# The third part of the values is signalled where it is finished, and TensorE waits for each bank where it uses it

### What does this kernel compute?

```
d = h @ w_dqkv; cq, ckv, kr = norm(d[:384]), norm(d[384:640]), rope(d[640:])
q = cq @ w_uq                          # per head 128 + 64
s = (q_nope . (ckv w_uk) + q_rope . kr) * SCALE
p = softmax(where(causal, s, NEG))
y = (p @ (ckv w_uv)) @ w_o             # ckv w_uv are the "values"
```

### Which lines change?

In the values of a pair, part 2 (third part, bank 2) used to have no signal of its own: VectorE waited for it through `bank_ready[2]`, which TensorE raised after the fourth part was finished. Now the semaphore `vx_ready` counts twice per pair, once after the third part and once after the fourth. `bank_ready[2]` is still raised by one after the fourth part. At the end of the projections TensorE used to wait until VectorE had copied all four parts; now it waits there for bank 1 alone, for banks 2 and 7 in front of the first transposes of unit 0, and for bank 0 in front of the first product with the values.

```diff
             def values(r, c):
                 if c < NC:
-                    dve.wait_ge(bank_ready[c], r * PAIR_SLOTS + G_PAIR + 5 + 1 + READY0[c])
+                    if c < NC - 1:
+                        dve.wait_ge(bank_ready[c], r * PAIR_SLOTS + G_PAIR + 5 + 1 + READY0[c])
+                    else:
+                        dve.wait_ge(vx_ready, 2 * r + 1)
...
-                    dve.wait_ge(vx_ready, r + 1)
+                    dve.wait_ge(vx_ready, 2 * r + 2)
...
                         if q == 1:
-                            if c == NC:
-                                ins.then_inc(vx_ready, 1)
-                            elif c < NC - 1:
-                                ins.then_inc(bank_ready[c], 1)
+                            ins.then_inc(bank_ready[c] if c < NC - 1 else vx_ready, 1)
...
-                pe.wait_ge(vx_ready, r + 1)
+                pe.wait_ge(vx_ready, 2 * r + 2)
                 pe.sem_inc(bank_ready[NC - 1], 1)
-                for c in range(NC):
-                    pe.wait_ge(bank_free[c], g + 6 + 1)
-                pe.wait_ge(vx_taken, r + 1)
+                pe.wait_ge(bank_free[1], g + 6 + 1)
...
                     pe.wait_ge(pn_ready, u0 + u + 1)
+                    if u == 0:
+                        pe.wait_ge(bank_free[2], r * PAIR_SLOTS + G_PAIR + 6 + 1)
+                        pe.wait_ge(vx_taken, r + 1)
...
                     pe.wait_ge(ol_ready, u0 + u + 2)
+                    if u == 0:
+                        pe.wait_ge(bank_free[0], r * PAIR_SLOTS + G_PAIR + 6 + 1)
```

### Where does the old version spend its time?

How to read it: one execution, slowest core, us unless ns; L and a number is a source line. 1 busy time by engine, 2 the same in 40 slices (tenths; PEclk the granted TensorE clock), 3 DMA queues, 4 the chain that set the end, 5 groups by cost and what they waited for, 6 DMA issues and landing times.

```text
span 3034.6 us, 56000 instructions
## 1 busy us (share of the span) xinstructions
PE 2945.9 (97%) x20989; PEld 2657.9 (88%) x20989; DVE 1042.6 (34%) x2212; ACT 630.3 (21%) x1426; POOL 1035.4 (34%) x1060
## 2 busy tenths in 40 slices
PE   6999999999999999999999999999999999999999
PEld 5899999879999999999885766767579999999999
DVE  4767867230010110202345455454561110111103
ACT  5121222141101101011533232232352001001014
POOL 3000002353333334335643332333254433343344
PEclk8999999999999999999999999999999999999999
DMA  7211111543234211111123213131231111111112
GB/s 266 85 43 44 43 43 44 186 147 115 72 104 124 68 51 43 54 41 42 52 95 93 86 58 101 45 104 47 88 119 42 40 50 48 42 49 42 55 39 80
DMA packets 310710, 226.84 MB, mean 75 GB/s; under 512 B 19203, under 2 KB 298614, under 8 KB 310150
## 3 DMA queue, kind: packets, MB, share of 16 engines
q1 hardware_dynamic: 294706, 206.24, 22.3%
q0 software_dynamic: 8192, 8.40, 1.0%
q10 hardware_dynamic: 7636, 9.88, 1.0%
HBM read 212.30 MB, written 12.17 MB: 74 GB/s over the span
## 4 chain that ended last, share of the span: by engine, by line
PE 92%; ACT 2%; DVE 2%; POOL 1%; SPq 1%; issue 1%; DMA 1%; POOLq 0%; PEldq 0%; ACTq 0%; DVEq 0%
PE bank L2170 24%; PE bank L2172 23%; PE bank L2171 23%; PE bank L2736 3%; PE bank L2658 2%; PE bank L2735 2%; PE bank L2679 2%; PE bank L2769 2%; PE bank L2289 1%; POOL hl L731 1%; PE bank L2438 1%; PE bank L2700 1%; PE bank L2410 1%; PE bank L2759 1%; PE bank L2455 1%
## 5 line engine op out<-in xcount | busy, mean ns | idle before, releaser
L2170 PE MATMUL bank<-hh,whi 128*128 128x344 f32 (+1 forms) x3468 | 1140.9, 329 | 38.8 <-POOL hl L731 14.3
L2171 PE MATMUL bank<-hl,whi 128*128 128x344 f32 (+1 forms) x3468 | 1114.9, 321 | 0.0
L2172 PE MATMUL bank<-hh,wlo 128*128 128x344 f32 (+1 forms) x3468 | 1114.6, 321 | 0.0
L2170 PEld LDWEIGHTS bank<-hh,whi 128*128 128x128 f32 x3468 | 656.8, 189 | 80.5 <-issue 28.1
L2171 PEld LDWEIGHTS bank<-hl,whi 128*128 128x128 f32 x3468 | 656.7, 189 | 2.4 <-issue 1.0
L2172 PEld LDWEIGHTS bank<-hh,wlo 128*128 128x128 f32 x3468 | 656.6, 189 | 0.5
L700 POOL CAST whi<-wst 128x1024 fp32r<-128x1024 f32 (+4 forms) x222 | 181.0, 815 | 1026.4 <-PE bank L2172 715.7
L702 POOL TENSOR_TENSOR wlo<-wst,whi 128x1024 fp32r<-128x1024 f32 (+4 forms) x222 | 400.4, 1804 | 17.8
L1827 DVE TENSOR_TENSOR atmp<-sil,bank 128x344 f32<-128x344 f32 x132 | 67.7, 513 | 938.5 <-PE bank L2172 924.4
L2170 PE MATMUL bank<-ahi,whi 128*128 128x344 f32 x1056 | 338.7, 321 | 0.0
L2171 PE MATMUL bank<-alo,whi 128*128 128x344 f32 x1056 | 337.4, 320 | 0.0
(11 more groups left out here) (337 smaller groups left out, 3000.5 us busy)
## 6 DMA issues: line engine op xcount, KB each, us to landing
wst<-in_w_gu SPq DMA_DIRECT2D x88, 512.0 KB
adaw<-in_w_ada SPq DMA_DIRECT2D x40, 1024.0 KB, 5.4
pk<-in_cache_ckv SPq DMA_DIRECT2D x256, 128.0 KB, 2.4
wst<-in_w_in_even SPq DMA_DIRECT2D x28, 512.0 KB
wst<-in_w_down SPq DMA_DIRECT2D x32, 384.0 KB
wst<-in_w_down SPq DMA_DIRECT2D x32, 320.0 KB
adae<-in_w_ada SPq DMA_DIRECT2D x4, 2048.0 KB, 16.1
pr<-in_cache_krope POOLq DMA_DIRECT2D x256, 32.0 KB, 2.1
```

What stands on the lines that cost most here:

```text
L2170: mm(out, wh_, xh_, start=start, stop=False)
L2171: mm(out, wh_, xl_, start=False, stop=False)
L2172: return mm(out, wl_, xh_, start=False, stop=stop)
```

### What were the times without the change?

| | before |
|---|---|
| time, median of 3 | 3036.09 us |
| profiled execution | 3036.69 us, span 3034.6 us |
| granted TensorE clock, mean of the span | 0.986 |
| TensorE (PE) busy | 2945.9 us, 97% |
| VectorE (DVE) busy | 1042.6 us, 34% |
| ScalarE (ACT) busy | 630.3 us, 21% |
| GpSimd (POOL) busy | 1035.4 us, 34% |
| chain that ended last | PE 92%, ACT 2%, DVE 2%, POOL 1% |

### What was predicted before the run?

TensorE was taken to bound the kernel where the change acts, standing still only between a pair's projections and its attention. The sum 3 x 1.25 + 0.85 = 4.6 us gave 3031.5 us, range 3029.6 to 3035.0.

### What happened to the run time?

Change in run time: -0.19%.

| | before | after |
|---|---|---|
| time, median of 13 runs | 3035.75 us | 3029.37 us |
| lowest and highest | 3031.74, 3039.53 us | 3024.28, 3034.84 us |
| ratio after / before | | 0.9981, 95% interval 0.9973 to 0.9990 |
| profiled execution | 3036.69 us, span 3034.6 us | 3033.32 us, span 3031.3 us |
| granted TensorE clock in that execution | 0.986 | 0.988 |

The change makes the kernel 0.19% faster, 5.8 us of 3036, with an interval of 3.0 to 8.2 us. Single executions of one kernel spread over 8 to 11 us, so only medians of many runs, or places in a trace, can be compared.

A forecast was written before the change was run, and what follows sets the result against it.

The forecast's parts named there:

- a band of 0.2%: Whole kernel: 0.15% faster, inside the band; chances: faster by more than that 0.13, within it 0.83, slower 0.04.
- The main cause: Between a pair's projections and attention: TensorE's standstill of about 1.7 us for VectorE's last two copies, four times, is removed.
- The new wait behind the old one: Before the probability transposes: they wait for VectorE's scale and begin some 0.1 us after it, fourth pair about 1.25 us earlier.
- 0.85 us was forecast: First pair: third copy gains nothing, scale still ends at 1595.94, transposes move from 1596.90 to about 1596.05, 0.85 us.
- The term that was mis-sized: Pairs two to four: third copy done earlier, scale ends earlier, transposes begin about 1.25 us earlier in each.
- The feared new waits for weights or cached pages: Attention and outputs: a new wait of about 3 us per pair, costing 12 us, time near 3043.5 us; slower 0.04.

### Why was the prediction right, and what it left out?

The prediction was that the kernel gets 4.6 us faster, 3031.5 us from 3036.09, inside a band of 0.2%. Measured were 0.19%, 3.0 to 8.2 us by the interval; the ratio 0.9981 applied to 3036.09 us gives 3030.3 us. The direction and the mechanism came out. That the size did too is in part luck: the waits brought 3.4 us in the traces where 4.6 were forecast, and the clock, which the forecast left out, made up for that and more.

**The main cause.** TensorE no longer stands still for 1.7 us between a pair's values and its attention while VectorE makes its last two copies. In the two traces that shortens the way from the last values matmul to the transposes of the first unit's probabilities by 0.90, 0.91, 0.91 and 0.96 us in the four pairs. Of these 3.7 us, 3.4 are waits; 0.27 us in the first pair and 0.05 us in the fourth are TensorE's clock, of which more below. Each half alone brings a part: with the third part's own signal alone 2.0 us of waits (the kernel 0.13% faster, 0.03 to 0.23%), with TensorE's waits moved alone 2.5 us (0.18% faster, 0.08 to 0.28%). They do not add up: with both, the transposes come when VectorE's scale of the probabilities has ended, and nothing that the change moves can bring them earlier.

**The new wait behind the old one.** The prediction said that the transposes would next hang on VectorE's scale and start some 0.1 us after its end. They do: TensorE's waits for the last copy (6.8 us over four pairs) are gone, and it waits 1.5 us in all for the scale. In the first pair, where the third copy sits behind the maxima and cannot move, 0.85 us was forecast and 0.90 measured. That they agree so well is luck: the forecast took the old start of the transposes from a row in which they were already late by 0.27 us of clock. At full clock they started 3.36 us after the last values matmul and not 3.62, and the wait that the change removed there was 0.63 us. The prediction also said that TensorE stands still only in front of the attention; it does so in the output products behind it too, three times for 1.51 to 1.95 us in the kernel before, for weights that GpSimd has yet to split.

**The term that was mis-sized.** For pairs two to four the prediction took the scale at its old 0.76 us and reached 1.25 us each; the waits measured 0.91. The scale now starts earlier and falls into GpSimd's split of the next weights, which is released when the values end: it takes 1.17 us. Before, that split ran beside the copy out of PSUM, which it did not slow (0.68 us). With GpSimd's signal held back until after the transposes the scale took 0.75 us in every pair, and in pairs two to four the transposes came 0.42 us earlier still, so this is shown. The Trainium skill's GPSIMD Engine Reference (Specifications, and Key points) states that GpSimd shares its SBUF interfaces with VectorE and contends with VectorE instructions in a 2-port performance mode or with two SBUF inputs. The trace agrees as far as it goes: the scale works SBUF to SBUF and grew by 0.41 us, the copy reads PSUM and did not. The scale reads one tensor, so by that page it would have to run in such a mode, which no run here shows.

**The term that was missing: the clock.** The prediction priced the standstill at its own length only. In the kernel before, two of the four standstills were followed by 3.4 us at half the granted clock (1.2 of 2.4 GHz), in which TensorE was busy all the time; from 2108.3 us eight transposes took 1.91 us where they take 1.04 to 1.09 at full clock. The changed kernel shows none of these between a pair's values and its attention, which is worth 2.7 us there in these two executions. That this belongs to the standstill, and is not chance, rests on two experiments. Filling it with 14 useless matmuls, all waits left as long as they were, made the kernel 0.18% faster (0.08 to 0.27%), raised the mean granted clock from 0.9854 to 0.9879, and left no stretch at half clock at the four places. Making it 2.5 to 2.8 us long gave all four places such a stretch, a mean clock of 0.9844 against 0.9859 beside it, and 0.24% more time (0.12 to 0.35%), of which the waits themselves account for 3.6 of 7.3 us. That loss by itself does not settle it, as the interval reaches down to the 3.6 us of the waits. Over its runs the changed kernel's mean clock is 0.9871. Seven kernels were profiled in all. In the part from 1590 to 2230 us, which holds the four pairs, each of their 18 stretches at half clock lies behind a pause of TensorE of 1.5 us or more. Other parts of the kernels have such stretches too, and not all of them follow a pause. The Trainium skill's page TensorE: Matmul & The Clock Gate (What's actually happening) says that the array's clock is gated by how busy TensorE has been of late, and that the point of transition differs between runs of one kernel. The traces agree with the first in that a pause comes ahead of each fall of the clock in that part. To the second they add that places in one execution differ too: of three standstills of 1.67 us, that of the fourth pair had half clock behind it, and those of the second and third had not.

**What stays open.** How the 5.8 us split between waits and clock. The places in the traces give 3.4 us for the waits. The clock's part changes from run to run. Stretches at half clock also follow the pauses for split weights in the output products, three times in the profiled execution of the changed kernel and once in that before. They ate part of the gain, as did 1.4 us that the changed kernel had lost before its first values, so that the span fell by 3.3 us only. The pauses in front of them were no longer than before (1.66 to 1.87 us, against 1.51 to 1.95), and with pauses of that kind a stretch at half clock followed in 10 of 21 cases, so chance may be all there is to it. Whether the change makes them more likely was not tried. Nor is it known why the mean granted clock rose less with the shorter waits (0.9862 with the signal alone, 0.9864 with the waits moved alone) than with the filled standstill (0.9879), all beside 0.9854. The feared new waits for weights or cached pages, which would have made the kernel slower, did not come: TensorE's waits for the split weights in the attention stages were 6.3 us before and are 6.2 us after, and neither trace shows it waiting for cached pages there.

### What carries over to other kernels?

A pause of TensorE can cost more than its length: look at the granted clock in the few microseconds behind it, and where a pause can't be removed, matmuls of no use in it can pay for themselves, as they did here by 0.18%. A duration read from a row may hold time at half clock already, so compare it with the same work in another pair before putting it into a sum. When a wait is removed, look in the rows for the next one behind it, and ask which other engine runs beside that instruction at its new place, as it may not keep its old duration. A signal that releases a third engine's work can be delayed to keep it off such an instruction, but look at what else that engine does. With GpSimd's signal moved behind the transposes, three pairs gained 0.42 us each, and in the first attention TensorE stood still once for 1.52 us in front of cached keys that GpSimd loads.

### What did the runs show of the hardware that was not expected?

- VectorE's scale of 128x1024 f32 from SBUF to SBUF took 0.75 us alone and 1.17 us with a GpSimd operation of two SBUF inputs (0.72 us long) beside it; a copy of 128x512 f32 from PSUM took 0.68 us beside the same GpSimd operation and 0.68 us without it.
- Between a pair's values and its attention, a TensorE pause of 1.7 us was followed by 3.4 us at half the granted clock in 3 of 5 cases, one of 2.5 to 2.8 us in 4 of 4, pauses of about 1 us or less in 0 of 15. In the output products, pauses of 1.5 to 2.2 us were followed by it in 10 of 21 cases. In all cases it began when TensorE was at work again, up to 1.8 us after it had resumed.
- Raising a semaphore in TensorE's own order took time in it: with the raise moved out from between the values and the small scores, these started 0.34 us after the start of the last values matmul and no longer 0.58 us.
